# The opening of a two-block transformer kernel: x also as rows, eight weight units in space of their own, one load queue, the strip product moved to the front

**Trace summary.** How to read it: one execution, slowest core, us unless ns; L and a number is a source line. 1 busy time by engine, 2 the same in 40 slices (tenths; PEclk the granted TensorE clock), 3 DMA queues, 4 the chain that set the end, 5 groups by cost and what they waited for, 6 DMA issues and landing times.

```text
span 1210.5 us, 16101 instructions
## 1 busy us (share of the span) xinstructions
PE 1202.1 (99%) x5720; PEld 995.1 (82%) x5720; DVE 833.7 (69%) x1303; ACT 495.8 (41%) x795; POOL 7.5 (1%) x18
## 2 busy tenths in 40 slices
PE   9999999999999999999999999999999999999998
PEld 8888888888888888888887888888888888887786
DVE  6868897797889987553367866566654444778862
ACT  7544333232333323552244534334433332355643
POOL 0000000000000000000000000000000000000000
PEclk9999999999999999999999999999999999999999
DMA  8533232222222232243322232232233534221211
GB/s 325 175 106 103 87 104 87 71 87 87 70 87 89 102 105 87 87 175 104 104 87 87 87 104 89 102 104 101 90 110 105 175 105 139 88 71 53 74 67 70
DMA packets 35843, 125.54 MB, mean 104 GB/s; under 512 B 4080, under 2 KB 5760, under 8 KB 35536
## 3 DMA queue, kind: packets, MB, share of 16 engines
q1 hardware_dynamic: 33424, 116.41, 28.4%
q0 software_dynamic: 928, 6.08, 1.5%
q10 hardware_dynamic: 1440, 2.36, 0.6%
HBM read 122.72 MB, written 4.21 MB: 105 GB/s over the span
## 4 chain that ended last, share of the span: by engine, by line
PE 99%; DMA 0%; DVE 0%; ACT 0%; issue 0%; ACTq 0%; DVEq 0%
PE acc L870 80%; PE acc L887 3%; PE side L1223 2%; PE acc L1223 2%; PE acc L892 1%; PE acc L954 1%; PE acc L1187 1%; PE side L1148 1%; PE acc L907 1%; PE side L1020 1%; PE side L1040 1%; PE side L971 1%; PE acc L971 1%; PE acc L942 1%; PE acc L1159 1%; DMA par<-params 0%
## 5 line engine op out<-in xcount | busy, mean ns | idle before, releaser
L1257 DVE TENSOR_TENSOR w_low<-w_raw,w_high 128x1024 fp32r<-128x1024 f32 x213 | 257.7, 1221 | 41.7 <-ACT w_high L485 38.5
L485 ACT ACTIVATE w_high<-w_raw 128x1024 fp32r<-128x1024 f32 x213 | 221.1, 1050 | 69.4 <-PE acc L870 53.4
L870 PE MATMUL acc<-h_high,w_high 128*128 128x512 f32 x880 | 218.1, 390 | 0.0
L870 PE MATMUL acc<-h_low,w_high 128*128 128x512 f32 x880 | 217.4, 389 | 0.0
L870 PE MATMUL acc<-h_high,w_low 128*128 128x512 f32 x880 | 217.3, 389 | 0.0
L870 PEld LDWEIGHTS acc<-h_low,w_high 128*128 128x128 f32 x880 | 165.2, 188 | 34.4
L870 PEld LDWEIGHTS acc<-h_high,w_low 128*128 128x128 f32 x880 | 165.2, 188 | 34.3
L870 PEld LDWEIGHTS acc<-h_high,w_high 128*128 128x128 f32 x880 | 164.6, 188 | 33.9
L1332 DVE SCALAR_TENSOR_TENSOR convs<-long_u,par,convs 128x510 f32<-128x510 f32 (+28 forms) x232 | 170.3, 734 | 6.6
L1542 DVE TENSOR_TENSOR gate<-acc,gate 128x512 f32<-128x512 f32 x16 | 11.1, 692 | 53.7 <-PE acc L870 52.1
L870 PE MATMUL acc<-f_high,w_high 128*128 128x512 f32 x176 | 43.9, 390 | 0.0
(11 more groups left out here) (341 smaller groups left out, 1737.9 us busy)
## 6 DMA issues: line engine op xcount, KB each, us to landing
w_raw<-weights SPq DMA_DIRECT2D x213, 512.0 KB, 3.2
x_in<-x SPq DMA_DIRECT2D x4, 512.0 KB, 10.1
x<-x POOLq DMA_DIRECT2D x1, 2048.0 KB, 8.5
rows_dram<-strip_dram POOLq DMA_DIRECT2D x1, 2048.0 KB, 11.5
w_raw<-weights SPq DMA_DIRECT2D x4, 384.0 KB, 7.1
mem_in<-mem ACTq DMA_DIRECT2D x4, 256.0 KB, 7.2
bias<-rows_dram POOLq DMA_DIRECT2D x1, 1024.0 KB, 7.0
out<-result ACTq DMA_DIRECT2D x4, 256.0 KB, 2.6
```

Source lines behind the costliest of these rows:

```text
L485: act.activation(w_high[:, s, :], raw[s][:, :], ACT.Copy).then_inc(weight_high, 1)
L870: mm = pe.matmul(acc[:, bank, 0:width], w[:, s, (skip + b) * P:(skip + b + 1) * P], moving[v][:, k, :], start=first and b == 0 and w is w_ ...
L1257: dve.tensor_tensor(w_low[:, s, :], raw[s][:, :], w_high[:, s, :].bitcast(F32), ALU.subtract)\
```

**Starting point.**

| what | value |
|---|---|
| median of 3 runs | 1212.67 us (1212.18 to 1212.84) |
| profiled execution: its own time | 1212.38 us |
| profiled execution: span | 1210.5 us |
| TensorE matmul busy | 1202.1 us, 99% of the span |
| VectorE busy | 833.7 us, 69% |
| ScalarE busy | 495.8 us, 41% |
| DMA over the span | 125.54 MB, mean 104 GB/s |
| DMA in the first of 40 slices | 325 GB/s |
| TensorE idle, by the chain of waits | 1.3 us before the zero products, 1.2 us before the first key product, 0.6 us at the memory's total |

**Task.**

```python
def _rmsnorm(x, g):
    r = lax.rsqrt(jnp.mean(x * x, axis=-1, keepdims=True) + EPS)
    return (x * r) * g

def _mixer(x, mem, ...):                 # x (1, 512, 1024), mem (1, 256, 1024)
    h = _rmsnorm(x, norm_mix_g)
    proj = h @ w_in                      # 1024 x 9216: three branches and their gates
    ...
    memn = _rmsnorm(mem, norm_mem_g)
    k, vm = jnp.split(memn @ w_kv, 2, axis=-1)
    ...                                  # 4 heads of 256 over the memory
    return merged @ w_o

def reference(...):
    x = x + _mixer(x, mem, ...)
    x = x + _conv_ffn(_rmsnorm(x, ...), ...)     # 1024 -> 2 x 2816 -> 1024
    x = _rmsnorm(x, norm_final_g)
    x = x + swa_sink_mixer(rms_norm(x, norm_g_2), ..., t5_table_2)   # 16 heads, window 128
    return rms_norm(x, final_g_2)
# swa_sink_mixer: s = q k / 8 + t5_table[t5_bucket(dist)]; softmax with a sink; (o * silu(z)) @ w_out
```

**Modification.**

- The four first units (three before) come in four chunks. The four chunks 0 come one by one, chunks 1 to 3 in pairs of units. The memory's first tile comes with its gains in one load on ScalarE's queue, tile 1 behind it, the other tiles on SyncE's queue between the chunks.
- VectorE rounds the first chunk of unit 0; the key products of a chunk go unit by unit, each pass waiting for its own operands. Two products of zeros run ahead (four before).
- Units 4 to 11 land in eight buffers of their own (`w_spare`), so that their loads wait for nothing.
- x comes a second time, as rows of tokens (`x_rows`, 2 MB). ScalarE squares each row tile and sums it in one instruction (`accum_out`). The sum over channel tiles on VectorE and the transposes of the total are gone for this norm.
- All these loads stand on SyncE's queue in the order 4 to 7, rows, 8, 9, parameters, x, 10, 11.
- The product for the bias strip (one 16 x 256 product and its trip to DRAM) moves from the middle of the down projection to the opening; ScalarE copies it.
- `spread` for x stands ahead of the first value slab (behind it before).

```diff
-EARLY = 3
+EARLY = SLOTS
+SPARE = 2 * SLOTS
...
+        mem_first = sb("mem_first", [P, MEM + 64], F32, 179)
+        w_spare = sb("w_spare", [P, SPARE, UNIT], F32, 129)
+        x_rows = sb("x_rows", [P, SEQ // P, D], F32, 64)
...
+        def raw_of(m, s):
+            return w_spare[:, 4 * (m - 1) + s, :] if isinstance(m, int) and m in (1, 2) else raw[s][:, :]
...
         # SyncE
+            for s in range(EARLY):
+                sp.dma_start(w_raw[:, s, 0:CHUNK], weights[s, :, 0:CHUNK]).then_inc(alone_landed[s], 16)
+            load_memory(1)
+            for c in range(1, CHUNKS):
+                at = c * CHUNK
+                for u in range(0, EARLY, 2):
+                    sp.dma_start(w_raw[:, u:u + 2, at:at + CHUNK],
+                                 weights[u:u + 2, :, at:at + CHUNK].rearrange("u p c -> p u c"))\
+                      .then_inc(first_landed[c][u // 2], 16)
+                if c < CHUNKS - 1:
+                    load_memory(c + 1)
...
+            load_spare(4, 5, 6, 7)
+            load_rows(0)
+            load_rows(1)
+            load_spare(8, 9)
+            sp.dma_start(par[:, :], params).then_inc(par_landed, 16)
             load_x(0)
             load_x(1)
-            load(1, 0)
-            load(1, 1)
+            load_spare(10)
             load_x(2)
-            load(1, 2)
             load_x(3)
-            load(1, 3)
-            with sp.Fori(2, ROUNDS) as m:
+            load_spare(11)
+            for s in range(SLOTS):
+                load(3, s)
+            with sp.Fori(4, ROUNDS) as m:
...
         # ScalarE
+            def x_squares(*tiles):
+                for t in tiles:
+                    act.wait_ge(x_rows_landed[t // 2], 16)
+                    act.activation(x_rows[:, t, :], x_rows[:, t, :], ACT.Square, accum_out=stat_col[:, t:t + 1])\
+                       .then_inc(x_summed, 1)
...
+            unit_high(4, 5, 6, 7)
             root(N_MEM, MEM // P)
-            unit_high(10, 11)
+            unit_high(8)
+            x_squares(0, 1, 2, 3)
+            unit_high(9)
             root(N_X)
...
         # TensorE
-            for width in (SEQ, SEQ, SEQ, MEM):
+            for width in (SEQ, SEQ):
                 pe.matmul(side[:, 3, 0:width], conv_sum[:, 0:P], conv_sum[:, 0:width], start=True, stop=True)
+            for c in range(CHUNKS):
                 for i in range(EARLY):
-                    key_part(i, k)
-            for i in range(EARLY, 6):
-                key_unit(i)
+                    key_part(c, i, c == 0 and i == 0)
+                if c == 0:
+                    pe.wait_ge(tables_landed, 16)
+                    pe.matmul(side[0:HEADS_B, 2, 0:2 * P], tables_sb[:, 2 * P:2 * P + HEADS_B], tables_sb[:, 0:2 * P],
+                              start=True, stop=True).then_inc(strip_done, 1)
+            key_unit(4)
             pe.wait_ge(consts_landed, 32)
             total(N_MEM, MEM)
-            key_unit(6)
-            key_unit(7)
-            total(N_X, SEQ)
+            for i in range(5, KT):
+                key_unit(i)
             spread(N_MEM, MEM)
+            spread(N_X, SEQ)
             value_slab(0, 0)
-            spread(N_X, SEQ)
...
         # VectorE
+            dve.wait_ge(alone_landed[0], 16)
+            dve.tensor_copy(w_high[:, 0, 0:CHUNK], raw[0][:, 0:CHUNK]).then_inc(first_high, 1)
...
+            unit_low(4, 5, 6)
             mean_square(N_MEM, MEM)
-            add_x_squares(5, 6, 7)
-            unit_low(8, 9)
+            unit_low(7, 8, 9)
             mean_square(N_X, SEQ)
```

More of the change, by code:

```diff
@@ L86 @@
 _at = 0
-for _name, _n in (("g_mem", KT), ("g_mix", KT), ("long_w", KT * TAPS), ("long_b", KT), ("ln_g", KT), ("ln_b", KT),
+for _name, _n in (("g_mix", KT), ("long_w", KT * TAPS), ("long_b", KT), ("ln_g", KT), ("ln_b", KT),
                   ("gate_b", 3 * KT), ("short_w", 3 * KT), ("g_ffn", KT), ("ffn_w", 3 * 2 * F_TILES),
@@ L95, with build @@
 N_MEM, N_X, N_LN, N_FFN, N_FINAL, N_LAST = range(-2, 4)
-def build(nc, weights, x, mem, params, consts, table, onehot, rows_g, out):
+def build(nc, weights, x, x_tokens, mem, params, consts, tables, rows_g, out):
     with ExitStack() as ctx:
@@ L151, in build @@
         mem_sq = sb("mem_sq", [P, CHUNKS, 2 * MEM], F32, 48)
-        x_sq = sb("x_sq", [P, KT, SEQ], F32, 64)
+        w_spare = sb("w_spare", [P, SPARE, UNIT], F32, 129)
+        x_rows = sb("x_rows", [P, SEQ // P, D], F32, 64)
         x1 = sb("x1", [P, KT, SEQ], F32, 80)
@@ L213, in build @@
         ffn_y = [gate[:, 0, :], gate[:, 1, :], conv_acc, conv_sum]
[L214 to L217, removed]
+        strip = probs[0:HEADS_B, 0, :]
+        tables_sb = convs[0:32, 0, 0:2 * P + HEADS_B]
         rstd_mem = gate[:, 0, 0:MEM]
@@ L235, in build @@
         landed = [sem(f"weights_landed{s}") for s in range(SLOTS)]
-        first_landed = [sem(f"first_landed{c}") for c in range(CHUNKS)]
+        alone_landed = [sem(f"alone_landed{s}") for s in range(EARLY)]
+        first_landed = [()] + [[sem(f"first_landed{c}_{i}") for i in range(2)] for c in range(1, CHUNKS)]
+        spare_landed = [sem(f"spare_landed{s}") for s in range(SPARE)]
+        first_high = sem("first_high")
+        mem_first_landed = sem("mem_first_landed")
+        x_rows_landed = [sem(f"x_rows_landed{i}") for i in range(2)]
+        x_summed = sem("x_summed")
         chunk_high = sem("chunk_high")
@@ L247, in build @@
         mem_added = sem("mem_added")
-        x_squared = sem("x_squared")
-        x_added = sem("x_added")
-        gain_landed = sem("gain_landed")
         par_landed = sem("par_landed")
@@ L366, in uses, with mem_tile, folds @@
             return R_Z - DOWN_SKIPS + m - R_LAST + (KT if s == Z_BANK else 0)
+        def raw_of(m, s):
+            return w_spare[:, 4 * (m - 1) + s, :] if isinstance(m, int) and m in (1, 2) else raw[s][:, :]
+        def mem_tile(k):
+            return mem_in[:, k, :] if k else mem_first[:, 0:MEM]
+        def folds(norm):
+            return norm + (3 if norm == N_MEM else 2)
         def stats(norm, n):
@@ L407, in _, with load_memory, load_spare @@
         def _(sp):
-            for c in range(CHUNKS):
-                at = c * CHUNK
[L410 to L414, removed]
+            for s in range(EARLY):
+                sp.dma_start(w_raw[:, s, 0:CHUNK], weights[s, :, 0:CHUNK]).then_inc(alone_landed[s], 16)
+            def load_memory(c):
+                tiles = slice(2 * c, 2 * c + 2)
+                sp.dma_start(mem_in[:, tiles, :], mem[:, 64:64 + KT * MEM].rearrange("p (k n) -> p k n", k=KT)[:, tiles, :])\
+                  .then_inc(mem_landed[c], 16)
+            load_memory(1)
+            for c in range(1, CHUNKS):
+                at = c * CHUNK
+                for u in range(0, EARLY, 2):
[4 more added lines that the diff above has]
+                    load_memory(c + 1)
+            def load_spare(*units):
+                for u in units:
+                    sp.dma_start(w_spare[:, u - SLOTS, :], weights[u]).then_inc(spare_landed[u - SLOTS], 16)
             def load(m, s):
-                sp.wait_ge(weight_low, 4 * m + (s - 3))
+                if isinstance(m, int) and m == 3:
+                    sp.wait_ge(weight_low, s + 1)
+                else:
+                    sp.wait_ge(weight_low, 4 * m + (s - 3))
                 sp.dma_start(raw[s][:, :], weights[4 * m + s]).then_inc(landed[s], 16)
@@ L421, in load_x, with load_rows @@
                 sp.dma_start(x_in[:, 2 * i:2 * i + 2, :], x[:, 2 * i:2 * i + 2, :]).then_inc(x_landed[i], 16)
+            def load_rows(i):
+                sp.dma_start(x_rows[:, 2 * i:2 * i + 2, :],
+                             x_tokens.rearrange("(t p) d -> p t d", p=P)[:, 2 * i:2 * i + 2, :])\
+                  .then_inc(x_rows_landed[i], 16)
+            load_spare(4, 5, 6, 7)
[3 more added lines that the diff above has]
+            sp.dma_start(par[:, :], params).then_inc(par_landed, 16)
             load_x(0)
             load_x(1)
-            load(1, 0)
-            load(1, 1)
+            load_spare(10)
             load_x(2)
-            load(1, 2)
             load_x(3)
-            load(1, 3)
-            with sp.Fori(2, ROUNDS) as m:
+            load_spare(11)
+            for s in range(SLOTS):
+                load(3, s)
+            with sp.Fori(4, ROUNDS) as m:
                 for s in range(SLOTS):
@@ L442, in _ @@
             pool.memset(conv_sum, 0.0).then_inc(zeros_set, 1)
+            pool.dma_start(tables_sb, tables).then_inc(tables_landed, 16)
             pool.dma_start(ones, consts[:, 0:P]).then_inc(consts_landed, 16)
@@ L446, in _ @@
             pool.memset(no_keys[:, :], NEG).then_inc(no_keys_set, 1)
+            pool.wait_ge(strip_ready, 1)
+            pool.dma_start(strip_dram[:, :], strip).then_inc(strip_stored, 16)
+            pool.wait_ge(strip_stored, 16)
             pool.wait_ge(ln_low, KT)
@@ L451, in _ @@
             pool.wait_ge(ffn_low, F_TILES)
```

(191 more changed lines are left out.)

**Outcome.** The edit hardly moved the run time (+0.22%).

Median 1214.99 us (1213.58 to 1216.68, 16 runs) against 1212.41 us (1212.13 to 1212.84, 16 runs) before: ratio 1.0022, 95% interval 1.0015 to 1.0028. The kernel became slower by 2.6 us, just past the 0.2% that the prediction called no change. The profiled execution took 1215.08 us, its span is 1213.2 us (1210.5 before).

A forecast was written before the change was run, and what follows sets the result against it. TensorE was taken to bound the kernel: 3 us from earlier keys, 0.4 from x's total and perhaps 0.4 from the strip, given back by waiting for x's root, net about +0.4: 1213.0 us (1209.8 to 1216.2).

The forecast's parts named there:

- no change: Whole kernel: time within 0.2% of before, forecast 1213.0 us, chance 0.53.
- the early start: Key products at the opening: first product at about 5.2 us instead of 8.10, the gain then given back; net about +0.4 us.
- slower: Whole kernel: slower than before by over 0.2%, chance 0.27.
- The keys were to end near 29 us, 3 us early: Memory's keys and their total: end near 29 us rather than 32, worth 3 us, plus 0.4 us of x's total left out.
- Unit 8 was not to be in before 24 us: Load queue: 8.0 MB up to unit 8 at 390 to 418 GB/s, from near 4 us, keep it out until 24 us.
- the root and its spread done at 32.5 to 33.5: Behind unit 8: roundings 1.04 each, squares 4.2, low part 1.23, small steps and spread about 1.0, ending at 32.5 to 33.5 us.
- TensorE stands some 4 us: Ahead of the first value slab: TensorE waits some 4 us for x's root; slabs begin up to 1.3 us later than before.
- The fallen clock: Behind the long wait: TensorE's clock lowered for a few microseconds, one of two ways to 1215.8 us; no chance of its own.
- The strip's product: Near the end of the kernel: the strip's product leaves the full stretch, worth perhaps 0.4 us.

**Why the prediction's sum was short, and what made the kernel slower.**

The prediction was: no change, 1213.0 us (1209.8 to 1216.2), with the early start given back by a wait for x's root. It came out slower by 2.6 us (1214.99 against 1212.41, ratio 1.0015 to 1.0028), inside the range; "slower" had been given a chance of 0.27. The wait for the root came as foreseen. But there was little early start to give back, the unit ahead of the root landed 2 us later than summed, and the clock's fall was left out of the sum.

- **The main cause.** TensorE waits 2.58 us, ahead of the first value slab (the first products of the memory's values), for the root of x's mean square, and behind that wait its granted clock is 0.59 and 0.56 from 34 to 38 us, which costs another 1.6 us. With the four squares of rows moved ahead of unit 8's rounding and the root ahead of unit 9's on ScalarE, and x's sums ahead of the low parts of units 8 and 9 on VectorE, loads untouched, the wait is gone and the kernel takes 1210.61 us: 4.4 us less than the change as made, and 1.8 us less than before it. With TensorE's spread of x's root alone put back behind the first slab it takes 1212.24 us. So the loss is one of order: the root stood behind the landing of a unit (26.1 us), two roundings and a low part that it doesn't need.
- **The keys were to end near 29 us, 3 us early: this step failed.** The first key product did come early (4.90 us, foreseen 5.2, before 8.10). But the second chunk of the weights landed near 9.3 us, TensorE's second chunk of products started at 10.26, and the keys were through 0.27 us earlier than before instead of 3 (31.18 against 31.45); with x's total left out, TensorE was 0.70 us ahead. With two more products of zeros ahead, so that the first key product came at 5.72 us instead, the keys ended no later (30.96 us). Here an early first product was worth nothing; the wait stood at the second chunk's landing. From 4 to 8 us the loads ran at 247 and 288 GB/s, against 305 and 359 before. From 4 to 6 us GpSimd's queue, with the constants and the strip's table, took 52.5% of the DMA engines' time for 0.14 MB, against 5.5% for 0.04 MB before; whether that held the chunks up was not tried.
- **Unit 8 was not to be in before 24 us, the root and its spread done at 32.5 to 33.5: right in kind, short by 1.2 to 2.2 us.** The stretches add up to 8.0 MB by 24.0 us, just as the sum had it, but the unit was complete only at 26.1, when 0.8 MB more had been moved; whether its last bytes or only its completion came late was not separated. Behind the landing the chain went as summed, 8.6 us where the sum had 8.5: 1.0 for unit 8, 4.25 for the squares, 0.95 for unit 9, 1.23 for its low part, the small steps, and the root's spread from 34.14 to the slab's start at 34.74 us.
- **"TensorE stands some 4 us": it stood 2.58 us**, since it arrived 2.2 us later than foreseen. That miss shortened the wait and cost no time, since the root sets the slab's start. The start, foreseen up to 1.3 us later than before (1.5 by the sum's own 33.5), came 2.7 us later (34.74 against 32.02).
- **The fallen clock** was named as the strongest way to a slower kernel, and not counted in the likeliest case. It fell: the first slab took 4.25 us instead of 2.84 with the wait filled by products of zeros. With them the clock stayed at 1.00 and the time was 1214.13 us, 0.86 us less by the medians and 1.5 us less in the profiled executions. The other executions of the change point the same way: the three with the lowest mean granted clock (0.997) took 1216.05 to 1216.68 us, and the only one at 1.000 took 1213.61, though one at 0.999 took 1215.87. The Trainium skill, TensorE: Matmul & The Clock Gate, Part 1, says that the throttled clock is the resting state and that activity releases it; the trace agrees (1.00 while TensorE was busy up to 31 us, 0.59 behind the empty stretch).
- **The strip's product was to be worth 0.4 us at the end: more.** Between the first product of h and the end the profiled kernel gained 0.9 us; the strip's product had stood at 949.82 to 950.35 us in the down projection, that is 0.5 of it. The rest was not taken apart.
- **Not the cause: the supply of units.** TensorE waited for no value unit in any of these runs; its one wait for a later unit is that for unit 17's rounding, ahead of the first products of h (0.62 us, with the spread put back). Nor did loading by one queue cost much once it was full: it gave 377 and 373 GB/s from 8 to 12 us, where two queues had given 390 and 385 before, and 401 to 414 between 32 and 38 us. The Trainium skill, DMA: Bandwidth & Descriptors, Issuing engines are not separate DMA queues, says that loads run on the same 16 DMA engines whichever engine issued them; these rates, within 4% of each other in the same stretches, agree.

The sum by the profiled executions: 0.70 gained up to the memory's spread, 4.34 lost from there to the first product of h (the wait and the clock), 0.9 gained behind: 2.7 us of longer span.

**What to carry to other kernels.**

When a statistic moves to another engine, put it in that engine's program by when its result is needed, and look at what stands in front of it: a wait for a load in program order holds up everything behind it, also work whose data is long there. Here the squares, the root and the sums, each moved ahead of a rounding or low part that they did not need, turned +2.6 us into -1.8. Judge an early start by when the second portion of data lands, too. And where the granted clock falls behind an idle stretch of TensorE, price the stretch with the slower clock, not with its length alone.

**What the runs showed of the hardware that was not expected.**

- Behind a wait of 2.58 us, in a stream that had run without a gap for 20 us, the granted clock was 0.59 and 0.56 until 38 us. That cost nearly two thirds of the wait again (1.6 us). With four products of zeros at the start instead of two, the wait was 2.77 us and the clock 0.76, 0.50 and 0.88 from 34 to 40 us.
- In the full queue unit 8 landed well behind its share of the bytes: it was complete at 26.1 us, 2.1 us after the stretches had moved 8.0 MB, about as much as stood up to and with it.
- The sum that ScalarE takes along with the square cost next to nothing here: a row tile of 1024 takes 1.04 us, as plain rounding does, and the next one starts 1.04 us after it; the read of the sum (0.19 us) lies within that.
